# Mixture-of-experts steps of a two-layer decoder kernel: 32-slot blocks, 64-row outbound products, pair-wise weight layout

## Chip, cores and metric

The kernel runs on one core of one Trainium2 chip. The metric is the time of one execution on the device in microseconds (us).

## What is computed

Two layers, each with a token mixer of four head groups, a cross-attention and a mixture of experts, on 512 tokens of width 1024. The change touches the mixture of experts alone. Of 32 experts each token goes to two, within its best group of eight:

```python
g_idx = jnp.argmax(g_logits, axis=-1)
e_prob = jax.nn.softmax(e_logits[rows, g_idx], axis=-1)
top_p, top_i = lax.top_k(e_prob, TOP_K)                    # TOP_K = 2
weights = g_w[:, None] * (top_p / jnp.sum(top_p, axis=-1, keepdims=True))
expert_id = g_idx[:, None] * EXPERTS_PER_GROUP + top_i
...
def expert_block(args):
    tok, wt, e = args
    xb = t[tok]
    y = (jax.nn.silu(xb @ w_gate[e]) * (xb @ w_up[e])) @ w_down[e]
    return y * wt[:, None].astype(y.dtype)
```

Gate and up are 1024 x 256 per expert and down is 256 x 1024, all float32, so an expert is 3 MB and a pair of experts 6 MB. The results are summed back into the token rows and added to the residual stream.

## The kernel before

The four compute engines and SyncE (SP, which issues the weight loads) run programs of their own and meet at semaphores; each engine does its work in program order. The token stream `X` is held as four tiles of 128 tokens (`NT`), and each expert has 64 slots (`SLOTS`); slots of an expert that has more tokens go through an overflow loop.

**Sorting.** After the router, TensorE counts ranks, VectorE (DVE) computes for each token its place in a list sorted by expert, one list for token tiles 0 and 1 and one for tiles 2 and 3. `one_hot(t)` builds a one-hot matrix `G` for a tile, `low_part(t)` the low half `xlo` of its activations, TensorE multiplies (L2700 to L2706), and `sorted_gain(half)` on VectorE (L2040) and copies on ScalarE (ACT) bring the result into `xgT`. `list_spans()` (L2030 to L2034) computes for each expert where its tokens begin; `tiles_past()` (L2047 to L2057) and `padded_places()` (L2061 on) serve the overflow and the places. ScalarE copies an expert's tokens from `xgT` to `xw`: `from_first` the ones of the first list, `from_second` those of the second behind them.

**Steps.** Then 16 steps, one per pair of experts (`step_(p, parity, back)`; the first and the last are written out, the others are in loops of two). On TensorE a step is: gate and up products of both experts, eight chunks of the contraction, the two experts side by side on the two halves of the array's columns (`gu`, L2756; 32 matmul records); the outputs of the *previous* step brought back to the token rows (`bring_back`), five of eight products; two transposes of `hh` (L2268); the other three products; the down products (L2782, 16 records). A product of `bring_back` is 128 x 128 by 128 x 512, the selection matrix `Wt` times the high half `yhi` (L2717) and times the low half `ylo` (L2718) of the step's 128 output slots, one for each of four token tiles and two halves of the columns.

In a step ScalarE does, in this order: silu of the gate (L1345), `from_first` for the next step's `xw` (two copies), the copy `hhT` of the transposes, `windows_second` for the next step (two copies, then the signal `xw_ready`, on which TensorE's next `gu` waits), and the two halves of `yhi`. VectorE does: `spread`, which builds `Wt` (L2115, L2117, L2119), the product `hh` (L2134), eight additions to `X` (L2127), and the two halves of `ylo` (L2148). Both copies of `from_first` overwrite what the running `gu` reads, so they come behind it.

SyncE keeps two pairs of experts in SBUF: when `gu` of a step is done it issues the gate and up weights of the pair two further on (four transfers of 1 MB), when `down` is done the two down weights.

The last step's outputs are brought back behind the loop ("last comb"); in the last layer GpSimd (POOL) takes three of those additions.

## Time and profile before

| | |
|---|---|
| median of 3 runs | 1149.06 us (1148.71 to 1149.62) |
| the profiled execution | 1148.85 us, its span 1147.0 us |
| granted TensorE clock, mean | 0.987 |
| TensorE matmul busy | 1103.0 us (96%) |
| VectorE, ScalarE busy | 672.4 us (59%), 372.9 us (33%) |
| steps of layer 0 and layer 1 | 335.44 to 569.2 us, 901.47 to 1135.3 us |
| moved by DMA | 243.20 MB |

Busy time of an engine counts its instructions, overlapping ones once. A timeline row gives the start, the length, the engine and line, the tiles and the count of instructions merged in the row; in brackets stands how long the engine had been idle before and what ended that. "issue" means that the engine waited for nothing that the profile shows.

### The profile page before, as it was taken

Reading aid. Unit: us, or ns where it says so; the run is one execution under the profiler, and the core shown is the slowest. Engines: PE = TensorE matmul, PEld = TensorE weight load, DVE = VectorE, ACT = ScalarE, POOL = GpSimd, SP = SyncE. Lnnn points to the kernel's source line nnn. Section 1 sums busy time; section 2 is a strip of 40 time slices with the busy share of each in tenths; the row PEclk is TensorE's granted clock in tenths of the full one; section 3 lists DMA queues with packets and bytes.
Section 4 is the critical chain, followed back from the end, with each engine's and each line's share of the span. In section 5 each row is a group of like instructions: output and inputs, shape, how many; then the busy total and the mean of one; then the engine's idle time right before and its main releaser. Section 6 shows DMA issues by size and latency. Waiting matters only on the chain.

```text
span 1147.0 us, 16734 instructions
## 1 busy us (share of the span) xinstructions
PE 1103.0 (96%) x4876; PEld 600.0 (52%) x4876; DVE 672.4 (59%) x1580; ACT 372.9 (33%) x811; POOL 67.5 (6%) x123
## 2 busy tenths in 40 slices
PE   7999999999799999999999999999997999999997
PEld 4854555556574444444457545555566544444443
DVE  4236765467685555555652477655667755555554
ACT  5226331114433333333252263210243433333332
POOL 1000000000007000000000000000000250000001
PEclk9999999999889999999999999999997999999999
DMA  9031024500319999999641300245005299999992
GB/s 351 2 109 39 1 74 147 220 1 1 151 73 406 417 421 421 423 422 422 263 157 44 103 1 1 75 147 220 1 2 220 108 404 422 421 423 422 421 422 105
DMA packets 50925, 243.20 MB, mean 212 GB/s; under 512 B 6512, under 2 KB 16784, under 8 KB 25520
## 3 DMA queue, kind: packets, MB, share of 16 engines
q1 hardware_dynamic: 50048, 240.78, 52.6%
q0 software_dynamic: 384, 1.31, 0.3%
q8 instruction: 28, 0.46, 0.2%
q10 hardware_dynamic: 432, 0.38, 0.1%
q14 instruction: 33, 0.27, 0.1%
HBM read 240.36 MB, written 2.10 MB: 211 GB/s over the span
## 4 chain that ended last, share of the span: by engine, by line
PE 85%; DVE 7%; ACT 2%; issue 2%; DMA 1%; DVEq 1%; ACTq 0%; POOLq 0%; SPq 0%
PE ps L2756 19%; PE ps L2300 12%; PE ps L2782 10%; PE ps L2564 9%; PE ps L2290 7%; PE ps L2717 6%; PE ps L2718 5%; PE ps L2268 5%; PE ps L2612 2%; PE ps L2383 2%; PE ps L2327 2%; DMA X<-in_x 1%; PE ps L2422 1%; PE ps L2619 1%; DVE xlo L2013 1%
## 5 line engine op out<-in xcount | busy, mean ns | idle before, releaser
L2756 PE MATMUL ps<-wgu,xw 128*64 128x512 f32 x1024 | 225.2, 592 | 0.2
L2127 DVE TENSOR_TENSOR X<-ps,X 128x512 f32<-128x512 f32 x253 | 154.5, 682 | 6.9 <-issue 6.1
L2300 PE MATMUL ps<-hT,ring 128*128 128x512 f32 x352 | 156.8, 595 | 0.0
L2756 PEld LDWEIGHTS ps<-wgu,xw 128*64 128x64 f32 x1024 | 73.5, 137 | 145.7 <-issue 144.0
L2782 PE MATMUL ps<-wdn,hhT 128*64 128x512 f32 x512 | 116.9, 598 | 0.0
L974 ACT ACTIVATE xw<-xgT 128x512 f32 (+1 forms) x132 | 81.9, 624 | 107.3 <-issue 92.9
L2564 PE MATMUL ps<-ring,yT 128*128 128x512 f32 x256 | 115.0, 596 | 0.9 <-DVE ssqY L1798 0.8
L2717 PE MATMUL ps<-yhi,Wt 128*128 128x512 f32 x256 | 106.6, 416 | 0.2
L2300 PEld LDWEIGHTS ps<-hT,ring 128*128 128x128 f32 x352 | 64.6, 190 | 69.8 <-issue 69.8
L2718 PE MATMUL ps<-ylo,Wt 128*128 128x512 f32 x256 | 100.9, 394 | 0.0
L2148 DVE SCALAR_TENSOR_TENSOR ylo<-ps,ws,yhi 128x512 fp32r<-128x512 f32 x64 | 48.1, 751 | 63.8 <-ACTq L1370 63.3
L2564 PEld LDWEIGHTS ps<-ring,yT 128*128 128x128 f32 x256 | 46.7, 190 | 53.3 <-issue 51.7
L2134 DVE TENSOR_TENSOR hh<-ps,silu 128x256 f32<-128x256 f32 x32 | 13.6, 425 | 102.0 <-ACTq L1346 102.0
L1345 ACT ACTIVATE silu<-ps 128x256 f32<-128x256 f32 x32 | 12.3, 385 | 185.0 <-PE ps L2756 185.0
L1525 DVE SCALAR_TENSOR_TENSOR X<-ps,rstdY,X 128x512 f32<-128x512 f32 x64 | 48.0, 751 | 34.6 <-PE ps L2564 32.0
L2782 PEld LDWEIGHTS ps<-wdn,hhT 128*64 128x64 f32 x512 | 33.8, 136 | 65.7 <-issue 65.6
L2717 PEld LDWEIGHTS ps<-yhi,Wt 128*128 128x128 f32 x256 | 48.2, 188 | 35.5 <-issue 26.2
L2290 PE MATMUL ps<-ring,hT 128*128 128x288 f32 (+1 forms) x256 | 59.0, 393 | 0.0
L2290 PEld LDWEIGHTS ps<-ring,hT 128*128 128x128 f32 x256 | 48.5, 190 | 9.9
L2718 PEld LDWEIGHTS ps<-ylo,Wt 128*128 128x128 f32 x256 | 48.2, 188 | 8.4
L974 ACT ACTIVATE yhi<-ps,ws 128x512 fp32r<-128x512 f32 x64 | 44.0, 687 | 24.1 <-PE ps L2782 13.5
L1446 DVE TENSOR_TENSOR hT<-ps,packed 128x512 f32<-128x512 f32 x48 | 33.2, 692 | 25.6 <-PE ps L2268 21.1
(364 smaller groups left out, 1344.5 us busy)
## 6 DMA issues: line engine op xcount, KB each, us to landing
wgu<-in_w_gate SPq DMA_DIRECT2D x64, 1024.0 KB, 10.3
wgu<-in_w_up SPq DMA_DIRECT2D x64, 1024.0 KB, 12.4
wdn<-in_w_down SPq DMA_DIRECT2D x64, 1024.0 KB, 12.6
ring<-in_w_in SPq DMA_DIRECT2D x8, 1024.0 KB, 6.6
ring<-in_w_mix_out SPq DMA_DIRECT2D x12, 512.0 KB, 6.3
w_kv<-in_xa_w_kv SPq DMA_DIRECT2D x4, 1024.0 KB, 8.5
ring<-in_w_in SPq DMA_DIRECT2D x2, 2048.0 KB, 15.5
ring<-in_w_in SPq DMA_DIRECT2D x2, 1536.0 KB, 14.0
```

Of the source, the lines that this page charges most:

```text
L974: return nc.scalar.activation(dst, src, ACT.Copy, scale=scale)
L1525: stt(xh, bank, rstdY[:, g, t:t + 1], xh, ALU.mult, ALU.add).then_inc(freed(("mix", t, g, h)), 1)
L2127: tt(xh, bank, xh, ALU.add).then_inc(mfreed((what, n)), 1)
L2148: stt(ylo[:, parity, c], bank, ws[:, bass.ds(p, 1)], yhi[:, parity, c].bitcast(F32), ALU.mult, ALU.subtract).then_inc(mfreed(("down", h)), 1)
L2268: return nc.tensor.transpose(out_, in_, ident[0:k, 0:k])
L2290: last = mm(bank[:, n:n + c1 - c0], lhs[:, c, t * P:(t + 1) * P], w[:, c, c0:c1], start=c == 0, stop=c == KD - 1)
L2300: last = mm(bank, w[:, c, c0:c0 + P], hT[:, c, :], start=c == 0, stop=c == KD - 1)
L2564: last = mm(bank, yT[:, c, t * P:(t + 1) * P], w[:, c, 0:512], start=j == 0, stop=j == 1)
L2717: mm(bank, w, yhi[:, parity, c], start=True, stop=False)
L2718: mm(bank, w, ylo[:, parity, c], start=False, stop=True).then_inc(mfilled((what, n)), 1)
L2756: last = mm(bank[r], xw[:, c, j, 0:SLOTS], wgu[2 * parity + j][:, :, c, :], start=c == 0, stop=c == KD - 1)
L2782: last = mm(bank[r], hhT[:, c, r], wdn[2 * parity + j][:, c, h * 512:(h + 1) * 512], start=c == 0, stop=c == 1)
```

## The change

An expert's 64 slots become two blocks of 32 (`WINDOW`). The 128 output rows of a pair are laid as block 0 of expert 0, block 0 of expert 1, block 1 of expert 0, block 1 of expert 1. First-list tokens fill the slots from the front, second-list tokens end at slot 63. Block 0 so holds tokens of tiles 0, 1 and 2 alone, block 1 of tiles 1, 2 and 3; tokens that don't fit go to the overflow. On the inputs used no expert of either layer has more than 59 tokens, nor over 18 from tile 0 or tile 3, so neither kernel has overflow work.

- `bring_back` issues products of 64 rows: per half of the columns three rounds (`ROUNDS`), each with two row halves of the array working for two different token tiles, times `yhi` and `ylo`: 24 products of 64 rows in a step in place of 16 of 128 rows. Rounds 0 and 1 of the first half stand between the two halves of `gu`; round 2 of it and rounds 0 and 1 of the second behind `gu`; round 2 of the second behind the transposes.
- The down products write four groups of 32 rows instead of two of 64 (32 products' worth of records in a step, not 16).
- VectorE adds tiles 0 and 3 (first half) before `hh`, six afterwards.
- `list_spans` computes more and stands behind `low_part(2)`; a new `slot_ranks` stands ahead of `tiles_past`; ScalarE waits for the spans later.
- Gate and up weights of a pair are laid out on the host so that one transfer of 2 MB carries one half of the contraction for both experts (16 KB in a row per partition), and down is one transfer of 2 MB. The first half is issued when half of `gu` is done.

```diff
-LAST_ORDER = (0, 2, 4, 6, 1, 3, 5, 7)
-BY_POOL = (0, 4, 1)
+WINDOW = SLOTS // 2
+ROUNDS = ((2, 1), (0, 3), (1, 2))
+BACK_BANKS = {(2, 0): 0, (1, 0): 1, (0, 0): 2, (3, 0): 3, (2, 1): 5, (1, 1): 7, (0, 1): 2, (3, 1): 3}
+LAST_ORDER = ((0, 0), (3, 0), (1, 0), (2, 0), (1, 1), (3, 1), (0, 1), (2, 1))
+BY_POOL = ((0, 0), (2, 0), (0, 1))
+
+
+def row_place(quarter):
+
+    return quarter % 2, quarter // 2 * WINDOW
 
 
...
-MOE_COUNTS = dict(xw_ready=1, Wt_ready=1, silu_ready=1, hh_ready=1, hhT_ready=1, yhi_ready=2, ylo_ready=2)
+MOE_COUNTS = dict(gu_half=1, one_window=4, xw_ready=1, Wt_ready=1, silu_ready=1, hh_ready=1, hhT_ready=1, yhi_ready=2, ylo_ready=2)
...
-            def load_gate_up(l, pair_of_layer, ps_):
-                for j in range(2):
-                    s = 2 * ps_ + j
-                    e = l * NE + pair_of_layer * 2 + j
-                    flat = wgu[s][:].rearrange("p u c n -> p u (c n)")
-                    sp.dma_start(flat[:, 0, :], expert(wg_d, e)).then_inc(gu_in[s], 16)
-                    sp.dma_start(flat[:, 1, :], expert(wu_d, e)).then_inc(gu_in[s], 16)
+            def load_gate_up(l, pair_of_layer, ps_, half):
+                sp.dma_start(wgu[ps_][:, half].rearrange("p j c u n -> p (j c u n)"),
+                             pair_rows(wgu_d[half], l * PAIRS + pair_of_layer)).then_inc(gu_in[ps_][half], 16)
 
             def load_down(l, pair_of_layer, ps_):
-                for j in range(2):
-                    s = 2 * ps_ + j
-                    e = l * NE + pair_of_layer * 2 + j
-                    sp.dma_start(wdn[s][:].rearrange("p c n -> p (c n)"), expert(wd_d, e)).then_inc(dn_in[s], 16)
+                sp.dma_start(wdn[ps_][:].rearrange("p j c n -> p (j c n)"),
+                             pair_rows(wd_d, l * PAIRS + pair_of_layer)).then_inc(dn_in[ps_], 16)
 
             def load_pair(l, pair_of_layer, ps_):
-                load_gate_up(l, pair_of_layer, ps_)
+                for half in range(2):
+                    load_gate_up(l, pair_of_layer, ps_, half)
                 load_down(l, pair_of_layer, ps_)
...
                 with sp.Fori(1, PAIRS // 2) as i:
                     for parity in range(2):
+                        wait_apart(sp, S["gu_half"], mdone(l, 2 * i + parity - 2, "gu_half", 1))
+                        load_gate_up(l, 2 * i + parity, parity, 0)
                         multiplied(l, 2 * i + parity - 2, ("gu",))
-                        load_gate_up(l, 2 * i + parity, parity)
+                        load_gate_up(l, 2 * i + parity, parity, 1)
                         multiplied(l, 2 * i + parity - 2, ("down", 1))
                         load_down(l, 2 * i + parity, parity)
...
-                wait_apart(act, S["spans_ready"], done(l, "spans_ready", 1))
                 for half in range(HALVES):
                     if half == 1:
+                        wait_apart(act, S["spans_ready"], done(l, "spans_ready", 1))
...
                 def list_spans():
 
                     dve.wait_ge(S["rank_kept"], done(l, "rank_kept", 1))
-                    ts(rt[:, 4, n_lists:n_lists + NE], first_count, float(SLOTS), None, ALU.min)
-                    tt(counts, first_count, rt[:, 1, NE:2 * NE], ALU.add)
-                    tt(rank[:, 2:4], rank[:, 2:4], first_count.unsqueeze(1).to_broadcast([P, 2, NE]), ALU.add)
+                    ts(kept_0, first_tile, float(WINDOW), -float(WINDOW), ALU.is_gt, ALU.mult)
+                    stt(kept_1, third_tile, float(WINDOW), count_1, ALU.add, ALU.min)
+                    dve.drain()
+                    stt(kept_0, kept_0, float(SLOTS), count_0, ALU.add, ALU.min)
+                    dve.drain()
+                    ts(room, kept_0, -1.0, float(SLOTS), ALU.mult, ALU.add)
+                    tt(over_0, count_0, kept_0, ALU.subtract)
+                    dve.drain()
+                    tt(kept_1, kept_1, room, ALU.min)
+                    dve.drain()
+                    ts(base_1, kept_1, -1.0, float(SLOTS), ALU.mult, ALU.add)
                     dve.drain()
                     nc.vector.tensor_copy(spans, rt[:, 4, 0:3 * NE])
                     signal("spans_ready")
+
+                def slot_ranks():
+
+                    by_list = [P, HALVES, NT // HALVES, NE]
+                    limit = rt[:, 9, 0:2 * NE].rearrange("p (g e) -> p g e", g=HALVES).unsqueeze(2).to_broadcast(by_list)
+                    jump = rt[:, 9, 2 * NE:4 * NE].rearrange("p (g e) -> p g e", g=HALVES).unsqueeze(2).to_broadcast(by_list)
+                    moved = rt[:, 5].rearrange(by_half, g=HALVES, e=NE)
+                    tt(moved, rt[:, 0].rearrange(by_half, g=HALVES, e=NE), limit, ALU.is_ge)
+                    tt(count_1, count_1, kept_1, ALU.subtract)
+                    ts(count_0, over_0, float(SLOTS), None, ALU.add)
+                    tt(start_0, start_0, room, ALU.subtract)
+                    tt(start_1, start_1, kept_1, ALU.add)
+                    dve.drain()
+                    tt(moved, moved, jump, ALU.mult)
+                    tt(rank[:, 2:4], rank[:, 2:4], base_1.unsqueeze(1).to_broadcast([P, 2, NE]), ALU.add)
+                    tt(counts, count_0, count_1, ALU.add)
+                    dve.drain()
+                    tt(rank, rank, r32(5), ALU.add)
+                    dve.drain()
...
                 def step_(p, parity, back):
                     if back:
                         spread(parity)
+                        bring_back(p, "comb", ((0, 0), (3, 0)))
                     dve.wait_ge(S["silu_ready"], mdone(l, p, "silu_ready", 1))
                     bank = ps[:, step.job[("gu",)][0], :]
                     tt(hh[:], bank[:, FF:2 * FF], silu[:], ALU.mult).then_inc(mfreed(("gu",)), 1)
                     signal("hh_ready")
                     if back:
-                        bring_back(p, "comb", range(8))
+                        bring_back(p, "comb", ((1, 0), (2, 0), (1, 1), (0, 1), (3, 1), (2, 1)))
...
                 chosen(dest, r32(5), slice(NT // HALVES, NT))
                 ts(dest_2[:], dest[:], -float(SEQ), None, ALU.add)
-                list_spans()
+                dve.drain()
                 one_hot(2)
                 low_part(2)
+                list_spans()
                 nc.vector.memset(xgT[:, :, 2 * SEQ:SORTED], 0.0)
                 sorted_gain(0)
                 low_part(3)
                 one_hot(3)
+                slot_ranks()
...
-                def bring_back(p, what, which, parity):
-                    for n in which:
-                        bank = mbank_of(l, p, (what, n))
-                        w = Wt[:, parity, (n // 2) * P:(n // 2 + 1) * P]
-                        c = slice((n % 2) * 512, (n % 2 + 1) * 512)
-                        mm(bank, w, yhi[:, parity, c], start=True, stop=False)
-                        mm(bank, w, ylo[:, parity, c], start=False, stop=True).then_inc(mfilled((what, n)), 1)
+                def bring_back(p, what, half, rounds, parity):
+                    c = slice(half * 512, (half + 1) * 512)
+                    of = p - 1 if what == "comb" else p
+                    for r in rounds:
+                        if r == 2:
+                            wait_apart(pe, S["one_window"], mdone(l, of, "one_window", 2 * half + 2))
+                        for part, y in enumerate((yhi, ylo)):
+                            for window, t in enumerate(ROUNDS[r]):
+                                first, final = r < 2 and part == 0, r > 0 and part == 1
+                                name = (what, (t, half))
+                                bank = mbank_of(l, p, name) if first else ps[:, BACK_BANKS[t, half], :]
+                                rows = slice(window * HALF, (window + 1) * HALF)
+                                last = mm(bank, Wt[rows, parity, t * P:(t + 1) * P], y[rows, parity, c],
+                                          start=first, stop=final)
+                                if final:
+                                    last.then_inc(mfilled(name), 1)
+                                if r == 0 and part == 1:
+                                    last.then_inc(S["one_window"], 1)
...
-                    for j in range(2):
-                        pe.wait_ge(gu_in[2 * parity + j], uses_before(l, p, parity) * 32 + 32)
                     for c in range(KD):
                         if first and c == KD // 2:
                             pe.wait_ge(S["xw_ready"], mdone(l, 0, "xw_ready", 1))
+                        if c % (KD // 2) == 0:
+                            pe.wait_ge(gu_in[parity][2 * c // KD], uses_before(l, p, parity) * 16 + 16)
                         for j in range(2):
                             r = slice(j * SLOTS, (j + 1) * SLOTS)
-                            last = mm(bank[r], xw[:, c, j, 0:SLOTS], wgu[2 * parity + j][:, :, c, :],
+                            last = mm(bank[r], xw[:, c, j, 0:SLOTS], wgu[parity][:, 2 * c // KD, j, c % (KD // 2)],
                                       start=c == 0, stop=c == KD - 1)
+                        if c == KD // 2 - 1:
+                            last.then_inc(S["gu_half"], 1)
+                            if back:
+                                pe.wait_ge(S["ylo_ready"], mdone(l, p, "ylo_ready", 0))
+                                pe.wait_ge(S["Wt_ready"], mdone(l, p, "Wt_ready", 0))
+                                bring_back(p, "comb", 0, (0, 1), 1 - parity)
                     last.then_inc(mfilled(("gu",)), 1)
                     if back:
-                        pe.wait_ge(S["ylo_ready"], mdone(l, p, "ylo_ready", 0))
-                        pe.wait_ge(S["Wt_ready"], mdone(l, p, "Wt_ready", 0))
-                        bring_back(p, "comb", range(5), 1 - parity)
+                        bring_back(p, "comb", 0, (2,), 1 - parity)
+                        bring_back(p, "comb", 1, (0, 1), 1 - parity)
                     else:
                         slot_places()
                     pe.wait_ge(S["hh_ready"], mdone(l, p, "hh_ready", 1))
@@ -2768,19 +2846,19 @@
                         last = flip(bank[:, c * P:(c + 1) * P], hh[:, c::2])
                     last.then_inc(mfilled(("hhT",)), 1)
                     if back:
-                        bring_back(p, "comb", range(5, 8), 1 - parity)
+                        bring_back(p, "comb", 1, (2,), 1 - parity)
                     else:
                         slot_weights()
-                    for j in range(2):
-                        pe.wait_ge(dn_in[2 * parity + j], uses_before(l, p, parity) * 16 + 16)
+                    pe.wait_ge(dn_in[parity], uses_before(l, p, parity) * 16 + 16)
                     pe.wait_ge(S["hhT_ready"], mdone(l, p, "hhT_ready", 1))
                     for h in range(2):
                         bank = mbank_of(l, p, ("down", h))
                         for c in range(2):
-                            for j in range(2):
-                                r = slice(j * SLOTS, (j + 1) * SLOTS)
-                                last = mm(bank[r], hhT[:, c, r], wdn[2 * parity + j][:, c, h * 512:(h + 1) * 512],
-                                          start=c == 0, stop=c == 1)
+                            for quarter in range(4):
+                                j, first_slot = row_place(quarter)
+                                slots = slice(j * SLOTS + first_slot, j * SLOTS + first_slot + WINDOW)
+                                last = mm(bank[quarter * WINDOW:(quarter + 1) * WINDOW], hhT[:, c, slots],
+                                          wdn[parity][:, j, c, h * 512:(h + 1) * 512], start=c == 0, stop=c == 1)
                         last.then_inc(mfilled(("down", h)), 1)
...
```

## Rows read from the trace of the kernel before

**Rows 1.** Stretches, one step (from:to, length, then each engine's busy time, clock, DMA):
```profile
452.56:467.15 14.59, 14.59 (x69) 6.54 (x66) 8.19 (x14) 4.64 (x8) 0.00 (x0) 1.00 1.01 422
```
**Rows 2.** Timeline of that step, TensorE:
```profile
452.39 7.04 PE L2756 MATMUL ps<-wgu,xw 128*64 128x512 f32 x32
...
459.36 0.50 PE L2717 MATMUL ps<-yhi,Wt 128*128 128x512 f32 x1
...
461.80 0.39 PE L2268 MATMUL ps<-ident,hh 128*128 128x128 f32 x2
...
463.49 3.65 PE L2782 MATMUL ps<-wdn,hhT 128*64 128x512 f32 x16
...
466.98 1.46 PE L2756 MATMUL ps<-wgu,xw 128*64 128x512 f32 x6
```
**Rows 3.** Timeline of that step, ScalarE:
```profile
459.48 0.39 ACT L1345 ACTIVATE silu<-ps 128x256 f32<-128x256 f32 x1 [6.03 <-PE ps L2756]
...
460.66 1.35 ACT L974 ACTIVATE xw<-xgT 128x512 f32 x2 [0.80 <-issue]
...
462.23 0.39 ACT L974 ACTIVATE hhT<-ps 128x256 f32<-128x256 f32 x1 [0.21 <-PE ps L2268]
...
464.12 0.64 ACT L974 ACTIVATE xw<-xgT  x1 [1.50 <-issue]
...
465.54 0.64 ACT L974 ACTIVATE xw<-xgT  x1 [0.79 <-issue]
```
**Rows 4.** Timeline of the step before it, ScalarE:
```profile
446.13 1.36 ACT L974 ACTIVATE xw<-xgT 128x512 f32 x2 [0.84 <-issue]
447.63 0.39 ACT L974 ACTIVATE hhT<-ps 128x256 f32<-128x256 f32 x1
```
**Rows 5.** Timeline of the step of rows 2, VectorE:
```profile
453.68 0.75 DVE L2148 SCALAR_TENSOR_TENSOR ylo<-ps,ws,yhi 128x512 fp32r<-128x512 f32 x1 [0.22 <-ACTq L1370]
...
459.93 0.42 DVE L2134 TENSOR_TENSOR hh<-ps,silu 128x256 f32<-128x256 f32 x1 [3.79 <-ACTq L1346]
```
**Rows 6.** DMA issues, 350 to 365 us, then 1047 to 1062 (KB each, median us to landing):
```profile
wgu<-in_w_gate SPq DMA_DIRECT2D x2, 1024.0 KB, 8.2
...
wgu<-in_w_gate SPq DMA_DIRECT2D x2, 1024.0 KB, 12.4
```
**Rows 7.** Timeline, TensorE, 64-row products with 128-row ones behind them:
```profile
244.29 1.13 PE L2333 MATMUL ps<-kTx,qTx 64*128 64x256 f32 x8
245.35 1.98 PE L2564 MATMUL ps<-ring,yT 128*128 128x512 f32 x4
```
**Rows 8.** Timeline, VectorE, small operations that each wait for the one before:
```profile
332.30 0.19 DVE L2055 TENSOR_TENSOR rt<-rt 128x32 f32<-128x32 f32 x1
332.58 0.19 DVE L2057 SCALAR_TENSOR_TENSOR rt<-rt,iota 128x32 f32<-128x32 f32 x1
...
336.59 0.29 DVE L2063 TENSOR_TENSOR rt<-rt 128x128 f32<-128x128 f32 x1
336.96 0.29 DVE L2065 TENSOR_TENSOR rt<-rt,iota 128x128 f32<-128x128 f32 x1
```
**Rows 9.** Timeline, from the spans to the first step of layer 0:
```profile
320.55 0.17 DVE L2030 TENSOR_SCALAR rt<-rt 128x32 f32<-128x32 f32 x1
...
321.36 0.49 DVE L2022 TENSOR_SCALAR G<-iota,dest 128x512 fp32r<-128x512 f32 x1
...
331.02 0.39 DVE L2047 TENSOR_TENSOR over<-rt,past 128x224 f32<-128x224 f32 x1
...
332.69 2.53 DVE L2040 TENSOR_SCALAR xgT<-ps,packed 128x512 f32<-128x512 f32 x3
...
334.64 0.73 ACT L974 ACTIVATE xw<-xgT  x2 [1.00 <-DVEq L1414]
...
335.44 7.09 PE L2756 MATMUL ps<-wgu,xw 128*64 128x512 f32 x32
```
**Rows 10.** Timeline behind the last step of layer 0, VectorE:
```profile
570.96 4.88 DVE L2127 TENSOR_TENSOR X<-ps,X 128x512 f32<-128x512 f32 x8
```

127 lines of the change are left out of this document (74 added, 53 removed).

## The prediction

> **What bounds the kernel now.** I read the chain of waits first: it names TensorE nearly everywhere, and in both expert stages it repeats one pattern, the gate and up products, a gap's worth of other TensorE work, the down products. The windows then give one such step: 14.59 us, TensorE busy for all of it at full clock, VectorE 8.19, ScalarE 4.64, the DMA engines' share 1.01 at 422 GB/s [rows 1]. So two resources look full. Which of them sets the time shows in the landings. A pair of experts is 6.29 MB, at 422 GB/s 14.9 us, some 0.3 more than a step. The backlog so has to grow, and it does: a gate transfer of an early step lands after 8.2 us, one of a late step after 12.4 [rows 6]. TensorE never waits for it, since each layer starts with two pairs loaded. TensorE is the bound, DMA the next one close behind it.
>
> The third thing to look at is ScalarE. It is only a third busy, yet its work in a step is one long series [rows 3]: silu at 459.48, two copies from 460.66, the copy of the transposes at 462.23, copies for the next step at 464.12 and 465.54, the last ending at 466.18. TensorE starts its next gate and up products at 466.98 [rows 2], and these need that last copy. Slack: 0.8 us. Below this slack TensorE's work can shrink without gain. The bracketed idle times are "issue" (0.80, 1.50, 0.79): no other engine's work ends them, and what TensorE does won't shorten them. Only the copy at 462.23 was let go by TensorE; in the step before it started 0.14 us behind the copies ahead of it [rows 4], so ScalarE was the later one there.
>
> **The steps, part by part.** I measure from silu's start, s.
>
> Behind `gu`. Before: s to the first down product 463.49 − 459.48 = 4.01 us, of which 16 products and two transposes fill 459.36 to 463.49 [rows 2]. That is 4.13 us, or about 0.23 per product with 0.4 for the transposes. After the change only eight side-by-side pairs stand there. A pair's price comes from the score products of 64 rows: eight records, four pairs, from 244.29 to the next product at 245.35, 1.06 us or 0.265 a pair, both changes of array shape included [rows 7]; the same number of columns pass per record as here (256 in two passes against 512 in one). Lower bound: the 0.22 of a record in the `gu` stream (7.04 by 32). Six pairs 1.6, transposes 0.4, two pairs 0.5: TensorE would be ready at about s + 2.5, 1.5 sooner. `hh` is ready at 460.35, s + 0.9, and is covered by the first six pairs [rows 5]. `hhT` isn't: its copy can't start ahead of 462.01 + 0.14 = 462.15 and ends at 462.54. A ScalarE result reaches TensorE some 0.07 us later (copy end 335.37, product 335.44 [rows 9]). So down starts at s + 3.13, and with its 3.49 to the next `gu` [rows 2] that would be s + 6.62. The next `gu` also wants `xw`: last copy end s + 6.70, less the 0.08 that `hhT` moved, plus 0.07, s + 6.69. TensorE thus goes from silu to the next `gu` in 6.69 us where it took 7.50: 0.81 saved.
>
> Within `gu`. Four pairs now stand between its halves, and they lengthen the path from `gu`'s start to silu, which was 7.09 us [rows 2, 3] and hid nothing. Cost 1.06 [rows 7], bounds 0.88 (four at 0.22) and 1.3 (two more shape changes than there, each dearer, from the column-wise form of `gu`). Their wait for `ylo` is covered: `ylo` of the step before ends at 454.43, 2.0 us behind the start of `gu` [rows 5], and with `gu` 0.8 nearer to silu at 2.8, while half of `gu` takes 3.4. Their two additions on VectorE stand ahead of `hh`; they end some 1.6 us ahead of silu and cost nothing.
>
> The down products in groups of 32 rows. No row shows four column groups at once. Lower bound nothing, as two groups stream side by side without loss (16 records in 3.49, 0.218 each [rows 2]). Upper bound: only two run at once, 3.49 more. Nearest is the row of the same line, so I take a small cost, 0.2, by the 0.05 that a pair lost in rows 7 over half the eight group slots. 0.07 of it is hidden by the wait for `xw` (6.69 against 6.62): 0.13.
>
> Step: 7.09 + 1.06 + 6.69 + 0.13 = 14.97 against 14.59, +0.38. By the lower bounds 7.09 + 0.88 + 6.69 = 14.66, still +0.07. That is the main reading: ScalarE's series takes back what the smaller products save, and four pairs were moved onto the part it doesn't cover. There are 14 such steps in a layer, 5.3 us.
>
> First and last step. In the first nothing is brought back: +0.2 for down, +0.15 for two more (half as wide) operations in `ranks_shown`: +0.35. The last has no copies for a next one, so the whole saving of about 1.4 counts there against 1.06 inserted and 0.2 for down: −0.1. Behind it VectorE's eight additions of 4.88 us set the end [rows 10]. They need the first pairs' banks, which now come after four pairs and not two products, but still ahead of 570.96; in the second half round 2 comes last and banks 2 and 3 must be free first, a stall of 0 to 0.6. I take +0.4, also in the last layer where GpSimd's share starts some 0.3 later.
>
> **Ahead of the steps.** From 320.5 to 334.4 VectorE works almost without a pause and TensorE waits for it. Small chained operations come 0.28 us apart, 128-wide ones 0.37 [rows 8]; a second one in a group costs about 0.1. `list_spans` took 320.55 to 321.36, 0.8 [rows 9]; it becomes six groups with two extra operations, 6 x 0.25 + 0.2 = 1.7: +0.9. That it moved behind `one_hot(2)` helps nobody, since TensorE takes up that tile later anyway. `slot_ranks` is new: 0.37 and four small ones, 0.37 and two small ones, 0.37: 1.7. It stands ahead of `tiles_past` (331.02) and `sorted_gain(1)` (332.69), whose second result releases the copy at 334.64 and that the first `gu` at 335.44 [rows 9]. Nothing hides either: +2.6 per layer, bounds 1.8 (ScalarE's first copies and TensorE's last tile share the delay) and 3.
>
> **DMA.** One or two large transfers for four, issued 3.5 us sooner. As TensorE doesn't wait for weights now, this frees nothing. It would matter if steps fell below 14.9. Should the new layout be slower than 15.3 us a pair or so, waits would appear; no row suggests so. Six issues become three, which SyncE hides. Overflow: none on either side.
>
> **Sum.** Per layer 2.6 + 0.35 + 5.3 − 0.1 + 0.4 = 8.55, twice 17.1, on the profiled execution's 1148.85: 1166. (The median of the runs is 0.2 above it, which is nothing here.) By low bounds per layer 1.8 + 0 + 1.0 + 0 = 2.8, 1154; by high ones 3 + 0.5 + 10 (0.7 a step) + 0.6, 1177.
>
> **Rivals.**
> - *TensorE stays the bound, faster.* If ScalarE's idle "issue" stretches gave way, a step would be 14.59 − 3.7 + 12 x 0.265 = 14.06, −0.53; with 2.6 ahead of the steps −4.8 a layer, 1139. The point: `xw` must be ready at s + 5.9, where rows 3 and 4 give 6.7 in every step. Against it too: DMA would bind near 14.9 when its lead is used up. 0.08.
> - *Four column groups lose throughput, slower still.* Down at some 4.4 us, +0.9 and not 0.2: +0.7 in 32 steps, 1188. The row speaks for no loss at two groups, none speaks of four. 0.08. Trainium skill, "TensorE: Matmul & The Clock Gate", Packing small matmuls, gives 2.38 times for three column tiles. By that share, four fifths of ideal, down would take 3.49 / 0.8 = 4.4 us, an estimate from that page, and the sum would be the 1188 of this rival; no row here shows more than two groups.
> - *The products don't run side by side* (the change doesn't do what it says). Serial 64-row products: inserted part 1.9, the part behind `gu` as long as before, +1.9 a step, 1148.85 + 57 + 6 = 1212. The score rows speak against it: 1.06 for eight records is half of what eight in a row would take. 0.04. Down groups only two at once: +3.49 in 32 steps, about 1276. 0.04.
> - *No change*: the low bounds throughout and less than 1 us ahead of the steps, 0.05.
>
> The forecast has 0.71. A measurement of this kernel can tell about 0.2% from no change. Faster 0.08, same 0.05, slower 0.87. The range for 8 in 10 takes in the bounds and the first slower rival: 1150 to 1190.
>
> **What would show it.** Right: in the step's timeline TensorE idles 0.5 to 0.9 us ahead of down with `hhT` as its releaser, or ahead of `gu` with `xw`; silu to the next `gu` about 6.7; the first `gu` of layer 0 near 338; step 14.9 to 15.1. Wrong: a step below 14.5 (ScalarE gave way), a down stretch over 4 us (column groups), `gu` waiting for weights (layout), eight 64-row records taking over 1.5 us (no side by side).

## The result, and the profile after

The changed kernel takes **1171.57 us** (median of 4 runs, 1169.66 to 1172.65) against 1148.99, a ratio of 1.0194 with the interval 1.0176 to 1.0212. The profiled execution took 1169.66 us, its span 1167.9. Forecast were 1166 and 1150 to 1190.

First the page of the changed kernel: span, TensorE's and VectorE's busy time, the chain of waits by engine, the groups of the gate/up (L2829) and down (L2860) products, the packets, and the issues of the gate/up weights.

```profile
span 1167.9 us, 18377 instructions
PE 1108.2 (95%) x5648; PEld 571.7 (49%) x5648; DVE 683.1 (58%) x1616; ACT 369.3 (32%) x811; POOL 79.8 (7%) x123
...
PE 83%; DVE 8%; issue 3%; ACT 2%; DVEq 1%; ACTq 1%; DMA 1%; POOLq 0%; SPq 0%
...
L2829 PE MATMUL ps<-wgu,xw 128*64 128x512 f32 x1024 | 233.4, 598 | 4.9 <-ACTq L1332 3.5
L2860 PE MATMUL ps<-wdn,hhT 128*32 128x512 f32 x1024 | 116.5, 594 | 8.9 <-issue 8.9
...
DMA packets 37103, 243.22 MB, mean 208 GB/s; under 512 B 4976, under 2 KB 15248, under 8 KB 23984
...
wgu<-in_w_gate_up SPq DMA_DIRECT2D x64, 2048.0 KB, 10.8
```

TensorE is still busy for 95% of the span, yet a steady step is longer. Its row in the windows (columns as in [rows 1]):

```profile
459.76:474.80 15.04, 14.69 (x92) 5.61 (x91) 8.38 (x14) 4.58 (x8) 0.00 (x0) 1.00 1.00 418
```

15.04 us where [rows 1] has 14.59, and TensorE now idles for 0.35 of it. The timeline of the step, TensorE and ScalarE:

```profile
459.76 3.65 PE L2829 MATMUL ps<-wgu,xw 128*64 128x512 f32 x16
...
463.35 0.50 PE L2786 MATMUL ps<-yhi,Wt 64*128 64x512 f32 x2
...
464.47 3.65 PE L2829 MATMUL ps<-wgu,xw 128*64 128x512 f32 x16
...
468.05 0.49 PE L2786 MATMUL ps<-yhi,Wt 64*128 64x512 f32 x2
468.17 0.38 ACT L1363 ACTIVATE silu<-ps 128x256 f32<-128x256 f32 x1 [6.76 <-PE ps L2829]
...
469.35 1.35 ACT L992 ACTIVATE xw<-xgT 128x512 f32 x2 [0.80 <-issue]
...
470.61 0.36 ACT L992 ACTIVATE hhT<-ps 128x256 f32<-128x256 f32 x1
...
471.11 3.64 PE L2860 MATMUL ps<-wdn,hhT 128*32 128x512 f32 x32 [0.30 <-issue]
...
473.92 0.64 ACT L992 ACTIVATE xw<-xgT  x1 [0.80 <-issue]
474.80 0.65 PE L2829 MATMUL ps<-wgu,xw 128*64 128x512 f32 x2
```

A steady step is one of the fourteen between the first and the last; as in the prediction, s is the start of its silu. From the start of `gu` to silu it is 468.17 − 459.76 = 8.41 us, where [rows 2, 3] give 7.09: +1.32. From silu to the next `gu` it is 6.63, where they give 7.50: −0.87. The four pairs between the halves take 464.47 − 463.35 = 1.12, and the two halves themselves 3.59 and 3.58. Behind silu the `hhT` copy follows ScalarE's two copies at once, and TensorE idles 0.30 ahead of down. The page names no releaser for this idle time ("issue"); that it is the `hhT` copy is shown by the second experiment. The last `xw` copy ends at 474.56, 0.24 ahead of the next `gu`.

**Where the 20.8 us between the profiled executions went.** Layer 0: 0.6 at the start of the kernel, 3.1 from there to the first `gu` (339.16 against 335.44, less the 0.6), 0.2 in the first step, 6.5 in the fourteen steady ones, 1.0 from the last `gu` to the key and value products of layer 1 (564.92 to 588.21, against 554.44 to 576.74). Layer 1: 2.3 ahead of its first `gu`, 0.2, 6.9, and nothing at the end. The 0.6 isn't the change's: the long TensorE group that begins at 30.79 in the kernel before and at 31.39 in the changed one begins between 30.87 and 32.89 in the experiments, those made from the kernel before among them.

The 1.0 at the boundary is a wait that takes the place of none before. TensorE's transposes of the memory for the next layer, in the changed kernel, stand behind a list of banks that VectorE's additions must give back:

```profile
581.35 4.88 DVE L2183 TENSOR_TENSOR X<-ps,X 128x512 f32<-128x512 f32 x8
...
585.09 2.03 PE L2327 MATMUL ps<-ident,memx 128*128 128x128 f32 x16 [1.21 <-DVE X L2183]
```

The list names banks 3, 4, 6 and 7, and banks 7 and 3 now come back with the fifth and sixth addition. The sixth ends at 585.01.

### The profile page after: what moved, and what is told of

It is laid out like the page before. It is cut to its first block, busy times and chain, and to the rows that moved or that the text cites. A ratio compares the mean times of both kernels' runs of the same rounds, so it can differ in the third digit from the quotient of the medians.

```text
span 1167.9 us, 18377 instructions
## 1 busy us (share of the span) xinstructions
PE 1108.2 (95%) x5648; PEld 571.7 (49%) x5648; DVE 683.1 (58%) x1616; ACT 369.3 (32%) x811; POOL 79.8 (7%) x123
## 2 busy tenths in 40 slices
DMA packets 37103, 243.22 MB, mean 208 GB/s; under 512 B 4976, under 2 KB 15248, under 8 KB 23984
## 4 chain that ended last, share of the span: by engine, by line
PE 83%; DVE 8%; issue 3%; ACT 2%; DVEq 1%; ACTq 1%; DMA 1%; POOLq 0%; SPq 0%
PE ps L2829 20%; PE ps L2359 12%; PE ps L2860 9%; PE ps L2623 8%; PE ps L2786 8%; PE ps L2349 7%; PE ps L2327 5%; PE ps L2481 3%; PE ps L2671 2%; PE ps L2442 2%; PE ps L2386 2%; DVE xlo L2039 1%; DVEq L1432 1%; PE ps L2392 1%; DMA w_kv<-in_xa_w_kv 1%
## 5 line engine op out<-in xcount | busy, mean ns | idle before, releaser
L2829 PE MATMUL ps<-wgu,xw 128*64 128x512 f32 x1024 | 233.4, 598 | 4.9 <-ACTq L1332 3.5
L2183 DVE TENSOR_TENSOR X<-ps,X 128x512 f32<-128x512 f32 x253 | 160.1, 685 | 25.9 <-PE ps L2786 18.8
L2829 PEld LDWEIGHTS ps<-wgu,xw 128*64 128x64 f32 x1024 | 68.9, 136 | 153.3 <-issue 147.2
L2860 PE MATMUL ps<-wdn,hhT 128*32 128x512 f32 x1024 | 116.5, 594 | 8.9 <-issue 8.9
L2786 PE MATMUL ps<-yhi,Wt 64*128 64x512 f32 x384 | 86.7, 442 | 0.4
L2786 PE MATMUL ps<-ylo,Wt 64*128 64x512 f32 x384 | 76.9, 392 | 0.0
L2860 PEld LDWEIGHTS ps<-wdn,hhT 128*32 128x32 f32 x1024 | 35.3, 109 | 74.0 <-issue 73.9
L2786 PEld LDWEIGHTS ps<-yhi,Wt 64*128 64x128 f32 x384 | 36.7, 184 | 60.5 <-issue 49.0
L1482 DVE TENSOR_REDUCE neg_max<-ps 128x4 f32<-128x1024 f32 (+3 forms) x28 | 31.1, 1110 | 28.9 <-PE ps L2387 13.6
```

Source lines behind the costliest of these rows:

```text
L2183: tt(xh, bank, xh, ALU.add).then_inc(mfreed((what, n)), 1)
L2786: last = mm(bank, Wt[rows, parity, t * P:(t + 1) * P], y[rows, parity, c], start=first, stop=final)
L2829: last = mm(bank[r], xw[:, c, j, 0:SLOTS], wgu[parity][:, 2 * c // KD, j, c % (KD // 2)], start=c == 0, stop=c == KD - 1)
L2860: last = mm(bank[quarter * WINDOW:(quarter + 1) * WINDOW], hhT[:, c, slots], wdn[parity][:, j, c, h * 512:(h + 1) * 512], start=c == 0, st ...
```

## The experiments

Edits are to the changed kernel unless it says otherwise. The kernel before measured 1148.9 to 1149.1 us beside all of them.

**None inside the stream.** All products of the outputs stand behind `gu`, and VectorE's two early additions behind `hh`:

```diff
-                            if back:
-                                pe.wait_ge(S["ylo_ready"], mdone(l, p, "ylo_ready", 0))
-                                pe.wait_ge(S["Wt_ready"], mdone(l, p, "Wt_ready", 0))
-                                bring_back(p, "comb", 0, (0, 1), 1 - parity)
...
-                        bring_back(p, "comb", 0, (2,), 1 - parity)
-                        bring_back(p, "comb", 1, (0, 1), 1 - parity)
+                        bring_back(p, "comb", 0, (0, 1, 2), 1 - parity)
+                        bring_back(p, "comb", 1, (0,), 1 - parity)
...
-                        bring_back(p, "comb", 1, (2,), 1 - parity)
+                        bring_back(p, "comb", 1, (1, 2), 1 - parity)
```

> The changed kernel with one edit: the four pairs of 64-row products that stand between the halves of the gate and up products go behind them, and VectorE's two additions with them. Theory (what TensorE does ahead of silu is on the path in full, what it does behind it is half covered by ScalarE's series): the 1.12 us insertion and the some 0.2 us that splitting the gate and up stream costs vanish ahead of silu (8.41 falls to about 7.09), and behind silu 2.94 us to the first down product grow to 3.4 or 3.5, where TensorE is then the later one. A step of 15.04 falls to 14.3, below the 14.59 of the kernel before; over 15 steps and two layers 22 us less than the changed kernel, so about 1149, within 3 us of the kernel before. Rival A (the cost is the 64-row form, wherever it stands): a step stays above 14.9 and the time within 5 us of 1171. Rival B (weights bind near 14.9 a step as soon as TensorE is quicker): gate and up products wait for their weights in the later steps, and the time comes out at 1155 to 1162.

1154.91 us (ratio 1.0043, 1.0029 to 1.0057). A steady step, TensorE and VectorE's additions. The row at 456.10 is from a view that begins at 456.16 and shows the second half of down by itself:

```profile
443.52 7.09 PE L2828 MATMUL ps<-wgu,xw 128*64 128x512 f32 x32
...
450.54 0.50 PE L2785 MATMUL ps<-yhi,Wt 64*128 64x512 f32 x2
...
451.77 4.87 DVE L2183 TENSOR_TENSOR X<-ps,X 128x512 f32<-128x512 f32 x8 [0.24 <-PE ps L2785]
...
452.26 0.40 PE L2785 MATMUL ps<-ylo,Wt 64*128 64x512 f32 x2
...
453.02 0.59 PE L2785 MATMUL ps<-yhi,Wt 64*128 64x512 f32 x2
...
453.36 0.48 PE L2785 MATMUL ps<-ylo,Wt 64*128 64x512 f32 x2
...
454.24 3.79 PE L2857 MATMUL ps<-wdn,hhT 128*32 128x512 f32 x32
...
456.10 1.92 PE L2857 MATMUL ps<-wdn,hhT 128*32 128x512 f32 x16
...
457.95 1.08 PE L2828 MATMUL ps<-wgu,xw 128*64 128x512 f32 x4
```

The step is 14.43 us, 0.61 below the changed kernel's and even 0.15 below the one before: the placement inside the stream is most of the loss. ScalarE's series has slack again (its last `xw` copy ends 0.9 ahead of the next `gu`), so what TensorE does sets this step. Silu (450.65) to down is 3.59 where it was 4.01: 12 pairs for 16 products at 0.23 each would save 0.93, and 0.42 came. Of the 0.51 that is missing, 0.40 lies where the shapes change around the transposes: from the last pair ahead of them (452.26) to the second behind them (453.36) is 1.10 us, where the kernel before takes 461.56 to 462.26, 0.70.

The other 0.1 is a wait for a bank, and so is a part of what follows. VectorE's eight additions follow each other every 0.6 us here, so the second ends at 453.06 and the seventh at 456.04. The second product of the pair at 453.02 wants the bank that the second addition gives back. It starts at 453.11, and this lag stays up to down. The second half of down wants bank 7, which the seventh addition gives back, and starts at 456.10, 0.12 later than the pace of the products before it would have it. Down to the next `gu` is thus 3.71 (3.49 before), and only some 0.1 of the 0.22 is its new form (see the run with 64-row groups).

The total missed 1149 by 6. The step came 0.13 above what was expected, 3.6 us in 28 steps, and in the profiled execution the first `gu` of layer 0 took 8.8 us and not 7.1 (last section). Against the kernel before, 5 us stay ahead of the steps.

**The hhT copy first on ScalarE.**

```diff
-                    if ahead:
-                        for j in range(2):
-                            from_first(j, first_span(2 * p + 2 + j))
                     bank = mfull(act, l, p, ("hhT",))
...
                     act.nop().then_inc(S["hhT_ready"], 1)
                     if ahead:
+                        for j in range(2):
+                            from_first(j, first_span(2 * p + 2 + j))
                         windows_second(p + 1)
```

> The changed kernel with one edit on ScalarE: in a step the copy of the transposes (hhT) stands ahead of the two copies for the next step's tokens, not behind them. Theory (ScalarE's order holds the down products back by 0.3 us in each step, and only by that): down starts at about s + 2.65 and not s + 2.94, where s is silu's start; the last copy for the next step then comes at about s + 6.4 and lets the next gate and up products start at s + 6.45, not 6.63. A step of 15.04 falls to 14.8 or 14.9, 4 to 6 us in all, about 1166. Rival (TensorE's own work is the bound behind silu as well): nothing changes, 1171 within 2. Rival (the copies for the next step bind as hard as hhT): 1171 or more, since they come 0.3 us later.

1226.89 us (1.0684). Down did start earlier, at silu + 2.58, but the next `gu` came at silu + 8.29:

```profile
484.35 0.39 ACT L992 ACTIVATE hhT<-ps 128x256 f32<-128x256 f32 x1 [1.64 <-PE ps L2326]
484.90 3.64 PE L2859 MATMUL ps<-wdn,hhT 128*32 128x512 f32 x32
485.54 1.35 ACT L992 ACTIVATE xw<-xgT 128x512 f32 x2 [0.81 <-issue]
...
489.73 0.64 ACT L992 ACTIVATE xw<-xgT  x1 [0.79 <-issue]
490.61 1.08 PE L2828 MATMUL ps<-wgu,xw 128*64 128x512 f32 x4 [2.07 <-ACTq L1339]
```

The 1.64 that ScalarE waits lengthens its series, and the next `gu` moves by just as much (+1.66). Here ScalarE is the releaser by name, and 490.61 − 490.37 = 0.24 us is what a finished `xw` copy takes to reach TensorE in this step. Ahead of the last step of the layer, which is written out and not in a loop, it is 592.26 − 592.19 = 0.07, as at the first `gu` of a layer:

```profile
591.55 0.64 ACT L992 ACTIVATE xw<-xgT  x1 [0.80 <-issue]
...
592.26 1.08 PE L2828 MATMUL ps<-wgu,xw 128*64 128x512 f32 x4 [1.89 <-ACTq L1339]
```

28 steps at +1.66 make 46 of the 55 us above the changed kernel. In the profiled execution the first half of `gu` took 1.7 us more at a lower clock behind four of them (last section).

**Down in two groups of 64 rows.** The four 32-row products of `down` become two of 64 rows, which leaves the output rows in the old order (the sums so belong to other slots).

```diff
-                            for quarter in range(4):
...
+                            for j in range(2):
+                                r = slice(j * SLOTS, (j + 1) * SLOTS)
+                                last = mm(bank[r], hhT[:, c, r], wdn[parity][:, j, c, h * 512:(h + 1) * 512],
+                                          start=c == 0, stop=c == 1)
```

> The changed kernel with the down products in two groups of 64 rows as in the kernel before, in place of four of 32. This changes part of the computation: the output rows of a pair stand in the old order, so they are brought back to other tokens. Theory (four column groups cost 0.2 us a step over two, and down is on the path now): down to the next gate and up products takes 3.49 us and not 3.69; about 0.1 to 0.2 of it shows, as the copies for the next step come next at some 0.1 us behind: a step of 14.85 to 14.95, 3 to 6 us less, about 1167. Rival (the 0.2 lies in the change of array shape from 64-row products to the down products, whichever their groups are): 3.69 stays and the time with it, 1171 within 2.

1171.16 us (1.0189), no change against the changed kernel's 1171.57. A step, from silu at 454.40:

```profile
457.38 3.65 PE L2859 MATMUL ps<-wdn,hhT 128*64 128x512 f32 x16 [0.34 <-issue]
...
460.12 0.64 ACT L992 ACTIVATE xw<-xgT  x1 [0.73 <-issue]
461.02 0.65 PE L2829 MATMUL ps<-wgu,xw 128*64 128x512 f32 x2
```

With 3.49 for down, as in [rows 2], the next `gu` could follow at 460.87. It comes at 461.02, silu + 6.62 as in the changed kernel and 0.26 behind the end of the last `xw` copy. What the four groups cost by themselves shows in the first step, where `xw` is ready 2 us ahead. First this run, then the changed kernel:

```profile
351.70 3.65 PE L2859 MATMUL ps<-wdn,hhT 128*64 128x512 f32 x16
...
355.18 1.03 PE L2829 MATMUL ps<-wgu,xw 128*64 128x512 f32 x4
...
350.74 3.64 PE L2860 MATMUL ps<-wdn,hhT 128*32 128x512 f32 x32
...
354.31 3.65 PE L2829 MATMUL ps<-wgu,xw 128*64 128x512 f32 x16
```

Down to the next `gu` is 3.48 us in two groups and 3.57 in four, so the four groups cost 0.09. In a steady step of the changed kernel 3.57 would end at 474.68, ahead of the `gu` at 474.80, so there it costs nothing.

**The lists later.** `sorted_gain(1)` ahead of `slot_ranks` and `tiles_past`, the token weights behind `hh`, the slot weights behind the first down.

```diff
+                sorted_gain(1)
                 slot_ranks()
                 tiles_past()
-                sorted_gain(1)
                 padded_places()
                 placed()
                 chosen(rank_k, rank)
-                token_weights()
```

> The changed kernel with VectorE's new slot_ranks and the old tiles_past moved behind the second half of sorted_gain, and token_weights behind the first step's hh (TensorE's small products for the slot weights then stand behind the first down products). Theory (the new work ahead of the steps is on the path because it holds sorted_gain back): the first gate and up products of layer 0 start near 336 and not 339.2, TensorE's idle 1.8 us ahead of them goes; hh of the first step comes about 1 us late, since the same work now stands there, so 1.5 to 2.5 us less per layer, 3 to 5 in all, about 1167.5. Rival (VectorE's total up to hh sets the time, wherever the work stands): the first step grows by what the start gains, 1171 within 1.5.

1171.43 us (1.019), no change against the changed kernel either. The first `gu` comes earlier (337.84 against 339.16), but the first step grows from 15.15 us to 16.67. The second step's `gu` starts at 354.51, where the changed kernel has 354.31, and the products inside it then wait for VectorE:

```profile
359.00 0.50 PE L2786 MATMUL ps<-yhi,Wt 64*128 64x512 f32 x2 [0.83 <-DVEq L1432]
```

**The layout alone**, on the kernel before: pairs in two transfers of 2 MB and one for down, the first half released halfway.

```diff
+                        if c % (KD // 2) == 0:
+                            pe.wait_ge(gu_in[parity][2 * c // KD], uses_before(l, p, parity) * 16 + 16)
...
+                        if c == KD // 2 - 1:
+                            last.then_inc(S["gu_half"], 1)
```

> The kernel before with the change's weight layout alone: gate and up of a pair in two transfers of 2 MB, down in one of 2 MB, the first half of gate and up released after the first half of the gate/up stream; products as before. Theory (TensorE never waits for weights in a step, so the layout neither gives nor takes): 1149 +- 1.5 us, step 14.58. Rival, the larger transfers land late or the halved stream costs something of its own (the gate/up stream in the changed kernel took 0.20 us more than its parts): step 14.6 to 14.8, so 1150 to 1155. Rival, the layout by itself gains: under 1147.

1149.23 us (0.9999, 0.999 to 1.0008). Step 14.58 (452.88 to 467.46). The layout of the weights neither gains nor loses, as TensorE didn't wait for them.

**Four products inside the stream of the kernel before.**

```diff
+                        if c == KD // 2 - 1 and back:
+                            pe.wait_ge(S["ylo_ready"], mdone(l, p, "ylo_ready", 0))
+                            pe.wait_ge(S["Wt_ready"], mdone(l, p, "Wt_ready", 0))
+                            bring_back(p, "comb", range(2), 1 - parity)
                     last.then_inc(mfilled(("gu",)), 1)
                     if back:
...
-                        bring_back(p, "comb", range(5), 1 - parity)
+                        bring_back(p, "comb", range(2, 5), 1 - parity)
```

> The kernel before, in whose steps the first four of the sixteen 128-row products of the outputs stand between the two halves of the gate/up stream; everything else is as before. It has the placement of the change without its 64-row form, layout or down product. Theory: gate/up start to silu 7.09 + 4 x 0.23 + 0.1 = 8.1, silu to the next gate/up 7.50 - 0.93 = 6.57 by TensorE's work, but ScalarE's series (from_first 1.35, hhT, two xw copies, 0.24 to TensorE) holds it at about 6.75; step 14.85 to 14.9, time 1149.1 + 29 x 0.3 = 1158 (1156 to 1161). Rival, the loss is of the 64-row form or the four column groups and not of the placement: 1149 (step 14.58).

1178.28 us (1.0248), 20 above what was expected. Placement alone, with none of the change's new forms, costs more than the whole change:

```profile
459.91 3.60 PE L2756 MATMUL ps<-wgu,xw 128*64 128x512 f32 x16
...
463.44 0.50 PE L2717 MATMUL ps<-yhi,Wt 128*128 128x512 f32 x1
...
468.27 0.38 ACT L1345 ACTIVATE silu<-ps 128x256 f32<-128x256 f32 x1 [7.28 <-PE ps L2756]
...
470.10 0.50 PE L2717 MATMUL ps<-yhi,Wt 128*128 128x512 f32 x1
...
470.70 0.50 PE L2717 MATMUL ps<-yhi,Wt 128*128 128x512 f32 x1
...
471.30 0.50 PE L2717 MATMUL ps<-yhi,Wt 128*128 128x512 f32 x1
```

`gu` start to silu is 8.36, +1.27 for 0.93 of work. Behind silu only 0.32 comes back (4.01 to 3.69): the last three outputs start 0.6 us apart, VectorE's pace of one addition, since they want banks that it hasn't given back. That wait the expectation had left out. The step is 15.54, 0.96 above the 14.58 before it: 0.34 for the cut of the stream, and 0.61 for this wait (0.32 came back of 0.93). The change doesn't have the second part, since its VectorE adds two outputs ahead of `hh`.

**Half of it inside, twice.** Only round 0 stands inside the stream, the additions behind `hh`. First with round 1 of the second half ahead of the transposes, then behind them (the diff):

```diff
-                                bring_back(p, "comb", 0, (0, 1), 1 - parity)
+                                bring_back(p, "comb", 0, (0,), 1 - parity)
...
+                        bring_back(p, "comb", 0, (1, 2), 1 - parity)
+                        bring_back(p, "comb", 1, (0,), 1 - parity)
...
+                        bring_back(p, "comb", 1, (1, 2), 1 - parity)
```

> The changed kernel with only round 0 of the first half's products inside the gate/up stream (two pairs instead of four), round 1 behind the stream, VectorE's first two additions behind hh. Theory (what stands inside the stream is paid in full, and what it takes off the TensorE work behind the silu comes back only down to ScalarE's series, 6.63 us from silu to the next gate/up): gate/up start to silu 7.13 + 0.56 + 0.2 = 7.9, silu to gate/up 7.30 - 0.46 = 6.84 (TensorE's), step 14.7, time about 1161 (1159 to 1163), between 1154.9 with none inside and 1171.6 with all. Rival, only the ScalarE bound costs, and moving TensorE work inside the stream is otherwise free: step 14.43, 1155. Rival, any interruption of the stream costs the same: 1170.

1193.43 us (1.0377). The same wait, now on the page by name; silu to the next `gu` took 7.8:

```profile
462.20 1.09 PE L2785 MATMUL ps<-yhi,Wt 64*128 64x512 f32 x2 [0.29 <-DVE X L2183]
```

> As the run with only round 0 of the first half inside the gate/up stream, but with round 1 of the second half behind the transposes, where VectorE's first two additions have given banks 2 and 3 back. Theory (that run's 15.8 us step had 7.9 us from gate/up start to silu as expected, and its other 7.8 us because products came ahead of VectorE's additions; without that wait the stream's interruption costs 0.56 + 0.2 and returns 0.46): gate/up start to silu 7.9, silu to the next gate/up 6.84, step 14.75, time 1163 to 1165. Rival, the wait was not the banks: 1185 to 1193 as before. Rival, the two additions behind hh cost by themselves here: 1170.

1176.92 us (1.025), step 15.2. `gu` start to silu 7.95 (460.66 to 468.61) where 7.9 was expected, silu to the next `gu` 7.26 where 6.84 was expected. A part of the wait for the second addition is left: it ends at 470.98, and the row at 470.51 is two products, the second of which starts at 471.03:

```profile
470.51 1.02 PE L2785 MATMUL ps<-yhi,Wt 64*128 64x512 f32 x2
```

The placements side by side, a steady step of each run in us:

| | `gu` start to silu | silu to next `gu` | step | time |
|---|---|---|---|---|
| kernel before | 7.09 | 7.50 | 14.59 | 1148.99 |
| changed kernel, four pairs inside | 8.41 | 6.63 | 15.04 | 1171.57 |
| changed, none inside | 7.13 | 7.30 | 14.43 | 1154.91 |
| changed, two pairs inside (second version) | 7.95 | 7.26 | 15.21 | 1176.92 |
| kernel before, four products inside | 8.36 | 7.18 | 15.54 | 1178.28 |

Two pairs moved so cost 0.82 and return 0.04 (7.30 to 7.26). All four, with their additions ahead of `hh` as in the change, cost 1.28 and return 0.67 (7.30 to 6.63). And a stream with work inside costs its work plus a constant: 7.95 − 7.13 − 0.46 = 0.36, 8.41 − 7.13 − 0.93 = 0.35, and in the kernel before 8.36 − 7.09 − 0.93 = 0.34.

**Delays alone**, on the kernel before: eleven idle VectorE operations (four behind `list_spans`, seven ahead of `tiles_past`).

```diff
+                    for _ in range(n):
+                        dve.drain()
+                        ts(over[:, 0:NE], iota[:, 0:NE], 1.0, None, ALU.add)
```

> The kernel before with idle VectorE operations (128x32, each behind a drain, results unused) where the change lengthens the chains ahead of the steps: four behind list_spans, seven ahead of tiles_past. Theory (the chain ahead of a layer's first gate/up is VectorE's, nothing covers it): 11 x 0.26 = 2.9 us per layer, 1149.0 + 5.7 = 1154.7 (1153.5 to 1155.5), and with it the delays account for about 5.5 of the change's 22 us. Rival, part is hidden behind the products ahead of the first gate/up: 1150 to 1152. Rival, the longer idle of TensorE ahead of the first gate/up lets its clock fall there: 1156 to 1158.

1155.64 us (1.0055, 1.004 to 1.007). Nothing hides them: the first `gu` of layer 0 comes 2.9 us later, counted from the long TensorE group ahead of it, and that of layer 1 another 3.4, where 2.9 was expected for each. The second rival came on top in one layer. The first `gu` of layer 0 and of layer 1, windows (the clock is the third figure from the end):

```profile
338.62:345.70 7.08, 7.08 (x33) 2.27 (x33) 5.84 (x18) 3.49 (x5) 0.00 (x0) 1.00 0.01 2
908.05:916.80 8.75, 8.75 (x33) 2.59 (x33) 6.00 (x18) 3.38 (x5) 0.00 (x0) 0.80 0.00 1
```

**All behind, lists later, banks moved.** The first and the fourth edit together; the memory transposes on banks 4, 6, 1, 7, then on 4, 6, 1, 0.

```diff
-            b.use(("memT", i, h), (4, 6, 7, 3)[2 * i + h])
+            b.use(("memT", i, h), (4, 6, 1, 0)[2 * i + h])
```

> The changed kernel with all products of the outputs behind the gate/up stream (as in the run with rounds 0 and 1 moved behind it), sorted_gain(1) ahead of slot_ranks and tiles_past, the token weights behind hh of the first step, and the next layer's memory transposes on banks 4, 6, 1, 7 instead of 4, 6, 7, 3. Theory: 1154.9 less 1.7 us per layer from the lists (here no product inside the second step's stream waits for the weights' list) less 1 us at the layer's boundary: 1150.5 (1148 to 1152), step 14.43; 1149 if the clock stays up through layer 0's first gate/up (8.8 us with it down, 7.1 with it up). Rival, the lists only move the wait into the second step: 1154. Rival, better than the kernel before: under 1147.

> As the run with all products behind the gate/up stream and the lists later, with the next layer's memory transposes on banks 4, 6, 1, 0: in that run they were on 4, 6, 1, 7 and still waited 1.20 us for VectorE's fifth addition (bank 7). Theory: the wait of 1.2 goes, at the one boundary between layers, 1152.0 - 1.0 = 1151.0. Rival, the transposes are followed by another wait (the copies behind them, or VectorE's eight additions of 4.9 us, end last anyway): 1152.0.

1151.97 us (1.0019, 1.001 to 1.0028) and 1152.59 (1.0029, 1.0018 to 1.0041). Neither took the wait of 1.20 at the boundary away, as TensorE's list of banks was written out beside the plan and still had 3 and 7 in it. With that list changed, and the first step filled (`rank_k` is also chosen behind `hh`):

```diff
-                given_back(3, 4, 6, 7)
+                given_back(0, 1, 4, 6)
...
-                given_back(5)
+                given_back(3, 5, 7)
...
-                        slot_places()
+                        slot_places(0)
...
                     last.then_inc(mfilled(("hhT",)), 1)
+                    if not back:
+                        slot_places(1)
```

> As the last run with all products behind the gate/up stream, with two more edits. At the boundary between layers TensorE waits, ahead of the memory transposes, for banks 0, 1, 4 and 6 alone (the last run still had a list with 3 and 7 written out there, whose sixth addition came 1.20 us late). In a layer's first step the transposes of hh stand between the two slot-place products, and rank_k is chosen behind hh, so that the 0.56 us wait for the hhT copy goes. Theory: 1152.3 - 1.2 - 2 x 0.56 = 1150.0 (1149 to 1151.5), level with the kernel before. Rival, VectorE's eight additions and the copies behind the memory transposes end last at the boundary: 1151.2. Rival, VectorE's chain to the slot weights ends last in the first step: only the boundary's 1.2 comes, 1151.1.

1149.68 us (1.0004, 0.9995 to 1.0013). The transposes follow at once, though the products behind them now wait for something else:

```profile
573.66 2.06 PE L2326 MATMUL ps<-ident,memx 128*128 128x128 f32 x16
...
577.03 1.53 PE L2480 MATMUL ps<-w_kv,hmT 128*128 128x512 f32 x3 [1.32 <-ACTq L1071]
```

The boundary is 0.9 us shorter than in the run before it (from the last `gu` to the key and value products 22.22 for 23.16), the first step 0.8 in layer 0 (15.84 for 16.67) and 0.6 in layer 1. The time is level with the kernel before and 22 us ahead of the change as it was made. No version was faster than the kernel before.

## Why the forecast held, and where its terms missed

The direction and the mechanism held: ScalarE's series caps what smaller products give back, and what was moved inside the stream is paid in full. The sum was 5.6 us low against the median and 3.7 against the profiled execution, and several terms were mis-sized. That the step came within 0.07 of the forecast is in part luck: inside `gu` it was 0.26 too low, behind silu 0.19 too high.

- **Within `gu`, +1.06.** Measured +1.32. The pairs cost less than the 0.265 taken, 0.23 each, but the shape changes and the cut stream cost 0.35 and not the little that the score products' row contained: 0.19 at the edges of the pairs (1.12 against 0.93), 0.15 as two halves of 3.59 and 3.58 replace the one stream of 7.02 of the first experiment (443.52 to 450.54). The remaining 0.04 is in that experiment's stream too (7.13 to silu where the kernel before has 7.09). This is the largest miss, 0.26 x 28 = 7 us. The Trainium skill, "TensorEngine Tiling (Array Packing)", Tiling Modes, says that changing the tiling mode drains TensorE. The traces agree in sign: 0.19 us at the edges of the four pairs, and 0.40 where two transposes stand between 64-row pairs.
- **Silu to the next `gu`, 6.69 + 0.13.** Measured 6.63. `xw` ended at s + 6.39, where s + 6.62 was taken, and reached TensorE 0.24 later, not 0.07; the two nearly cancel. The 0.13 for down wasn't there, as the run with 64-row groups shows.
- **The sign named in advance.** TensorE was to idle 0.5 to 0.9 us ahead of down or of `gu`. It idled 0.30 ahead of down. It was ready at s + 2.64 and not s + 2.5, and down started at s + 2.94 and not s + 3.13, since the `hhT` copy stood directly behind the two copies. The other signs came: silu to `gu` 6.63, step 15.04, the first `gu` of layer 0 at 339.16.
- **Step, +0.38.** So +0.45 (15.04 against 14.59): +1.32 − 0.87.
- **Down in four groups, +0.2.** Measured 0.09 where it shows by itself (3.57 against 3.48). The 3.71 of the first experiment has 0.12 of waiting for bank 7 in it. The rival with four fifths of the ideal, 4.4 us, falls. That was the share of the Trainium skill, "TensorE: Matmul & The Clock Gate", Packing small matmuls; here 32 quarter-width records take 1.03 times what 16 half-width ones do, and the measurement decides.
- **First step, +0.35:** +0.2. **Last step and tail, +0.3:** +1.0 in layer 0 and nothing in layer 1. The forecast looked for the stall in the last products' banks; it was in the next layer's transposes, which aren't in the last layer.
- **Ahead of the steps, +2.6:** +3.1 and +2.3, within the bounds of 1.8 and 3 but for 0.1. Eleven idle operations cost 6.6 in two layers by themselves, of which the lower clock is 1.7 in the profiled execution.
- **DMA.** No wait for weights, as forecast; 37103 packets for 50925, gate and up weights land after 10.3 us, against 12.4 and 14.5, in the stretch from 1047 to 1062, and no time comes from it.

The rivals: without side-by-side rows the pairs would be 0.46 each; they are 0.23. TensorE as the bound with a step of 14.06 needs the placement that the first experiment has, and even there it is 14.43, because of the shape changes around the transposes (0.40) and the two waits for banks (0.2).

What stays open: how the 0.15 inside the cut stream divides between its end and its new start, and why a finished `xw` copy takes 0.24 to 0.31 us to reach TensorE in the steps of a loop and 0.07 ahead of the first and the last step. Those two are written out in the program; whether that is the reason no run tests.

## What to carry to other kernels

Work moved into a stream of products ahead of a handover is paid in full plus a fixed price, and comes back only as far as the next engine's series allows; measure the slack of that series first. A product that comes earlier also wants its bank earlier, so follow the additions that give banks back, into the next layer too, and look for lists of banks written out by hand. Where arrays are cut into smaller shapes, order the work so that like shapes follow each other. This last advice is read from the gaps at the changes of shape; no run here tests an order made for it.

## What was unexpected of the hardware

- A cut in a stream of TensorE products costs 0.34 to 0.36 us beside the work put there, for 64-row pairs and for whole 128-row products alike.
- Four groups of 32 columns lose under 3% against two of 64 (3.57 against 3.48 us for the same down products).
- The clock can fall after a short idle time. In the run with the `hhT` copy first, the first half of `gu` behind 2.05 us of idle took 5.35 us and not 3.65, with a granted clock of 0.68 over it, so partly at 1.2 GHz and not 2.4; it took so long at four places of the trace, while behind the 2.07 us at 490.61 it took 3.65 at 1.00. With the delays alone the first `gu` took 7.09 behind 1.95 us of idle, and 8.78 at 0.80 behind 2.26. With none inside it took 8.78 at 0.81 behind 1.81, and in the changed kernel 7.09 behind 1.83. So the length of the idle time alone doesn't tell which way it goes. This can be a part of the spread between runs, which was not traced.

```profile
472.20 5.35 PE L2828 MATMUL ps<-wgu,xw 128*64 128x512 f32 x16 [2.05 <-ACTq L1339]
...
472.20:477.50 5.30, 5.30 (x18) 1.52 (x18) 2.89 (x5) 1.37 (x2) 0.00 (x0) 0.68 0.88 359
```
